# VectorE's order in the attention stage of a hybrid encoder layer: the finish of a group behind the out-projection's copy, the division of a pair behind the mLSTM work

## What was changed

A group's finish moves from the "both" steps to the "none" steps, where it stands behind the copy `pg` of the out-projection's unit. Its first part is cut in two, so that the parts go from 0 to 6 and not from 0 to 5. What GpSimd does for it, the transposition "yt" and the store of its result move with it. In the last group, items from 160 on, all steps are "third" before and after. The division of a pair, `normed`, moves from the head of its step to the end.

```diff
--- before.py
+++ after.py
@@ -663,7 +663,7 @@
                     if G >= 4:
                         third[8 * G - 3] = ("kt_f", G)
                 for og in range(16):
-                    third[8 * (og + 4) + 14] = ("yt", og)
+                    third[8 * (og + 4) + 15] = ("yt", og)
                 ada_order, wa_at, m = [], {}, 5
                 for n in range(4, 12):
                     for q in range(4 if n in (4, 5, 10, 11) else 2):
@@ -707,7 +707,7 @@
 
                 def fin_item(T):
                     kind, I = fill_at(T)
-                    return I if (kind == "third") == (I >= NI) and kind != "none" else None
+                    return I if kind == ("none" if I < NI else "third") else None
 
                 def of_item(I):
                     w, i = I // 32, I % 32
@@ -864,8 +864,8 @@
                                 load_vo(G - 4)
                         if fin_item(T) is not None and I % 8 == 1 and 4 <= I // 8 < 20:
                             load_sig(I // 8 - 4)
-                        if fin_item(T) is not None and I % 8 == 7 and 0 <= (I - 15) // 8 - 4 < 16:
-                            store_y4((I - 15) // 8 - 4)
+                        if fin_item(T) is not None and I % 8 == 0 and 0 <= I // 8 - 6 < 16:
+                            store_y4(I // 8 - 6)
 
                 def pool_stage2():
                     def load_wa(n, part):
@@ -925,10 +925,10 @@
                         I = fin_item(T)
                         if I is not None:
                             og = I // 8 - 5
-                            if 0 <= og < 16 and I % 8 == 3:
+                            if 0 <= og < 16 and I % 8 == 4:
                                 pool.wait_ge(dve_fin, 10 * og + 8)
                                 pool.tensor_tensor(out=hb[:], in0=hf[:], in1=hf[:], op=ALU.mult).then_inc(pool_hq, 1)
-                            if 0 <= og < 16 and I % 8 == 4:
+                            if 0 <= og < 16 and I % 8 == 5:
                                 pool.wait_ge(dve_fin, 10 * og + 9)
                                 pool.tensor_scalar(ssh[:], ssh[:], 1.0 / 128, EPS, op0=ALU.mult, op1=ALU.add).then_inc(pool_hq, 1)
                                 pool.wait_ge(pool_hq, 3 * og + 2)
@@ -1274,17 +1274,18 @@
                             dve.reciprocal(rr[:], rr[:]).then_inc(dve_fin, 1)
                             dve.wait_ge(dve_fin, f0 + 4)
                             dve.tensor_tensor(out=rr[:], in0=rr[:], in1=ebv, op=ALU.mult).then_inc(dve_fin, 1)
+                        elif part == 1:
                             dve.wait_ge(dve_fin, f0 + 5)
                             dve.tensor_tensor(out=hf[:], in0=H[:, :, 0, 0:128], in1=rr[:, :, 0:1].broadcast_to([128, 8, 128]), op=ALU.mult).then_inc(dve_fin, 1)
-                        elif part == 1:
+                        elif part == 2:
                             dve.tensor_tensor(out=hb[:], in0=H[:, :, 1, 0:128], in1=rr[:, :, 1:2].broadcast_to([128, 8, 128]), op=ALU.mult).then_inc(dve_fin, 1)
-                        elif part == 2:
+                        elif part == 3:
                             dve.wait_ge(dve_fin, f0 + 7)
                             dve.tensor_tensor(out=hf[:], in0=hf[:], in1=hb[:], op=ALU.add).then_inc(dve_fin, 1)
-                        elif part == 4:
+                        elif part == 5:
                             dve.wait_ge(pool_hq, 3 * og + 1)
                             dve.tensor_reduce(out=ssh[:], in_=hb[:], axis=AX.X, op=ALU.add).then_inc(dve_fin, 1)
-                        elif part == 5:
+                        elif part == 6:
                             dve.wait_ge(pool_hq, 3 * og + 3)
                             if og:
                                 dve.wait_ge(pe_yt, og)
@@ -1298,8 +1299,6 @@
                             out_copies(T // 16)
                         if T == 300:
                             dve_mk_scale(scale2, 32, gffnT, 1)
-                        if T >= 16 and T % 16 == 1:
-                            normed(T // 16 - 1)
                         if T >= T0 - 1:
                             kind, I = fill_at(T)
                             if kind == "both":
@@ -1320,6 +1319,8 @@
                                 third_step(I)
                             if fin_item(T) is not None:
                                 finish(fin_item(T))
+                        if T >= 16 and T % 16 == 1:
+                            normed(T // 16 - 1)
 
 
                 pA.close()
```

## The computation

```python
def axial_gqa_attention(q, k, v, q_g, k_g, tables):
    ...
        s = jnp.einsum('bkgqd,bksd->bkgqs', q_blk, kt).astype(jnp.float32) * scale
        p = jax.nn.softmax(s, axis=-1).astype(vt.dtype)
        return jnp.einsum('bkgqs,bksd->bkgqd', p, vt)

# mlstm_chunkwise, per chunk
        num = w_inter[..., None] * jnp.einsum('bhvd,bhtd->bhtv', C, qc) + jnp.einsum('bhts,bhsv->bhtv', s, vc)
        den = w_inter * jnp.einsum('bhd,bhtd->bht', n, qc) + jnp.sum(s, axis=-1)
        h = num / jnp.maximum(jnp.abs(den), jnp.exp(-m_t))[..., None]

# bidirectional_mlstm
    h = (h_fw + h_bw).transpose(0, 2, 1, 3)
    h = h * lax.rsqrt(jnp.mean(h * h, axis=-1, keepdims=True) + EPS)
    h = h * norm_g.astype(jnp.float32).reshape(MLSTM_HEADS, MLSTM_HEAD_DIM)
    h = h.reshape(B, S, MLSTM_WIDTH) * jax.nn.sigmoid(o_pre.astype(jnp.float32))

# reference
        mix = jnp.concatenate([y_attn, y_mem], axis=-1) @ w_out[l]
        x = x + g1[:, None, :] * mix
```

## Where the time went without the edit

| | |
|---|---|
| Time, median of 3 runs | 2487.7 us (2486.46 to 2488.13) |
| Profiled execution | 2489.7 us, span 2488.1 us on the slowest core |
| Spans of the 8 cores | 2471.4 to 2488.1 us |
| TensorE busy | 2255.7 us, 91% |
| VectorE busy | 1093.9 us, 44% |
| ScalarE busy | 1358.7 us, 55% |
| GpSimd busy | 570.8 us, 23% |
| Exponentials of attention (L1133) | 1,024, idle just before them 29.1 us, of it 26.7 us behind score matmuls (L956) |
| Mean granted TensorE clock | 0.987 |

### One profiled run, no edit

How to read it: one execution, slowest core, us unless ns; L and a number is a source line. 1 busy time by engine, 2 the same in 40 slices (tenths; PEclk the granted TensorE clock), 3 DMA queues, 4 the chain that set the end, 5 groups by cost and what they waited for, 6 DMA issues and landing times.

```text
span 2488.1 us, 55047 instructions; the slowest of 8 cores (2471.4 to 2488.1 us)
## 1 busy us (share of the span) xinstructions
PE 2255.7 (91%) x19330; PEld 1183.1 (48%) x19478; DVE 1093.9 (44%) x2096; ACT 1358.7 (55%) x1739; POOL 570.8 (23%) x872
## 2 busy tenths in 40 slices
PE   2899999888899999999898879999999999999997
PEld 1444444444555555555555434444444444444443
DVE  3566665311246556666555531515151515151512
ACT  1345554699999999999999961212121212121210
POOL 2232332111234444444332310101010101010100
PEclk9999999999999999999999989999999999999998
DMA  9733331533546654444322285353535353535241
GB/s 168 159 82 83 90 109 43 116 69 82 112 112 99 130 106 104 93 99 108 82 74 58 81 168 159 96 159 105 158 107 156 108 155 109 154 110 162 94 143 43
DMA packets 135130, 276.46 MB, mean 111 GB/s; under 512 B 16592, under 2 KB 45520, under 8 KB 132944
## 3 DMA queue, kind: packets, MB, share of 16 engines
q1 hardware_dynamic: 114464, 218.26, 31.7%
q0 software_dynamic: 20400, 54.67, 12.4%
HBM read 253.56 MB, written 68.71 MB: 130 GB/s over the span
## 4 chain that ended last, share of the span: by engine, by line
PE 56%; ACT 25%; issue 7%; DMA 6%; DVE 4%; POOL 1%; ACTq 1%; another core or an unknown queue 0%; SPq 0%; DVEq 0%; POOLq 0%
ACT s_PT L1133 22%; PE psall L1511 12%; PE psall L1517 12%; PE psall L1484 9%; PE psall L354 6%; PE psall L956 3%; PE psall L975 3%; PE psall L372 2%; DMA s_win<-w_in 2%; DMA out<-s_x2b 2%; PE psall L385 2%; PE psall L361 2%; PE psall L1463 1%; DMA s_x<-xa_s 1%; PE psall L390 1%
## 5 line engine op out<-in xcount | busy, mean ns | idle before, releaser
L1133 ACT ACTIVATE s_PT<-psall 128x1024 bf16<-128x1024 f32 x1024 | 946.0, 1091 | 29.1 <-PE psall L956 26.7
L956 PE MATMUL psall<-s_q_t,s_KT 64*128 64x512 bf16 x2048 | 403.1, 387 | 91.8 <-ACT s_PT L1133 83.5
L1563 ACT ACTIVATE s_sg<-psall 128x512 f32<-128x512 f32 x176 | 104.9, 596 | 465.6 <-PE psall L1511 465.6
L975 PE MATMUL psall<-s_Vaug,s_PT 128*128 128x65 bf16 x8192 | 344.3, 195 | 3.2 <-issue 2.8
L975 PEld LDWEIGHTS psall<-s_Vaug,s_PT 128*128 128x128 bf16 x8192 | 282.0, 98 | 121.2 <-issue 121.1
L1511 PE MATMUL psall<-s_KT,s_wgt 128*128 128x512 bf16 x1379 | 331.3, 380 | 5.7 <-ACT s_KT L1550 2.6
L1517 PE MATMUL psall<-s_KT,s_wut 128*128 128x512 bf16 x1381 | 330.4, 379 | 1.4
L1631 DVE TENSOR_TENSOR s_hid<-s_sg,psall 128x512 bf16<-128x512 f32 x176 | 120.8, 688 | 452.7 <-PE psall L1517 452.7
L1484 PE MATMUL psall<-s_wdT,s_hid 128*128 128x512 bf16 x1375 | 307.4, 379 | 8.3 <-DVE s_x2b L1605 5.7
L1511 PEld LDWEIGHTS psall<-s_KT,s_wgt 128*128 128x128 bf16 x1408 | 137.6, 98 | 172.4 <-issue 8.6
L1484 PEld LDWEIGHTS psall<-s_wdT,s_hid 128*128 128x128 bf16 x1408 | 137.0, 98 | 172.5 <-issue 9.4
(11 more groups left out here) (182 smaller groups left out, 2708.1 us busy)
## 6 DMA issues: line engine op xcount, KB each, us to landing
s_wgt<-wg_s SPq DMA_DIRECT2D x176, 256.0 KB, 2.8
s_wut<-wu_s SPq DMA_DIRECT2D x176, 256.0 KB, 2.7
s_xt<-x SPq DMA_DIRECT2D x36, 512.0 KB, 9.1
s_xt<-xa_s SPq DMA_DIRECT2D x26, 512.0 KB, 6.6
s_xt<-w_ada POOLq DMA_DIRECT2D x32, 256.0 KB, 5.4
s_QK<-qk_s SPq DMA_DIRECT2D x32, 256.0 KB, 4.7
out<-s_Osb POOLq DMA_DIRECT2D x16, 512.0 KB, 3.3
out<-s_x2b POOLq DMA_DIRECT2D x16, 512.0 KB, 4.0
```

Of the source, the lines that this page charges most:

```text
L956: mm = pe.matmul(ps[2 * sl + e][:, :], KT[hp:hp + 64, kt * 128:(kt + 1) * 128], q_t[qb % 2][hp:hp + 64, pr, :], start=True, stop=True)
L975: mm = pe.matmul(ps[4 + 2 * e][:, qs * 65:(qs + 1) * 65], PT[g % 6][:, e * 512 + qs * 128:e * 512 + (qs + 1) * 128], Vaug[:, kt, e, :], st ...
L1133: act.activation(out=PT[g % 6][:], in_=psall[:, sl * 1024:(sl + 1) * 1024], func=AF.Exp, scale=0.125).then_inc(act_exp, 1)
L1563: act.activation(out=sg[n % 2][:], in_=ps[2 * (j % 2)][:, :], func=AF.Silu).then_inc(act_sg, 1)
```

## A guess before measuring

ScalarE's exponentials were taken to bound the attention stage, with only 29.1 us of idle time to win. Eight stalling groups at about 2.1 us gave 17 us: 2488 - 17 = 2471 us, range 2465 to 2480.

## Timing with the edit

The kernel now needs 0.54% less time.

| | before | after |
|---|---|---|
| Time, median of 5 runs each | 2487.7 us (four at 2486.46 to 2488.13, one at 2715.1) | 2473.44 us (2472.51 to 2476.35) |
| Ratio, 95% interval | | 0.9946 (0.9934 to 0.9959) |
| Spans of the 8 cores, profiled run | 2471.4 to 2488.1 us | 2460.3 to 2471.8 us |
| Idle before the 1,024 exponentials, slowest core | 29.1 us | 15.8 us |
| Idle before those between 690 and 1440 us, median of the 8 cores | 23.5 us | 8.3 us |

By the medians, then, the stage behind attention begins 16.0 us earlier, and the spans are 14.2 us shorter.

The account below looks back on a forecast made before the run.

Parts of the forecast that it names:

- What bounds the stage: Attention stage: ScalarE's back-to-back exponentials, about 0.92 us each, set the pace; only their 29.1 us of idle time can be won.
- The main cause: Attention groups: the finish's first part stands ahead of copy s_pg, whose bank TensorE awaits ten times, 12.2 us.
- The price of one stall: Attention stage: ScalarE idles about 2.1 us per stalling group; eight of sixteen groups counted, so 17 us.
- The division: Attention stage: the pair's division moves out of the way of the mLSTM's copies; no size of its own given.
- The split: Finish's long first part cut in two, removing what held the copy; slack behind, a unit once in three 1.84 us steps.
- The way to the other side: First part and division delay the next transposition's copy: 1 us for each of 31 pairs, 2502 us; chance of slower 0.03.

## Review

### Why the prediction was right, and where its sum was off

The forecast was 2471 us, 17 us less; measured were 2473.44 us, 14.3 us less.

**What bounds the stage: right.** It was said that ScalarE's exponentials set the pace, so that only their idle time can be won. By the medians of the 8 cores, between 690 and 1440 us, that idle time fell from 23.5 to 8.3 us, 15.2 us less; the next stage began 16.0 us earlier and the span was 14.2 us shorter. The slowest cores of the two profiled executions differ by more, 16.3 us, of which only 11.3 us were won by the start of the feed-forward stage (1479.5 and 1468.2 us); there TensorE's wait for s_x2b, 5.7 us on the one and 0.4 us on the other, is a difference between cores, since another core of the kernel after has 4.6 us of it too. VectorE's busy time didn't fall (1093.9 us before, 1102.6 us after). The Trainium skill, "Perfetto Trace Analysis", section "Optimization Strategy", says to look for the gaps of the engine that limits a regime and for what blocks it there; this case's trace agrees: over the whole kernel TensorE is busiest (91%), but between 1186.42 and 1322.60 us of the trace before, 148 exponentials filled ScalarE without a stop.

**The main cause: right.** The place of the finish is what counts. It was said that the finish's operations stood ahead of the copy that frees the out-projection's PSUM bank, and that TensorE, waiting for that bank, made the exponentials' scores late. With one line changed, so that the finish comes behind that copy, the median span of the cores with an undisturbed clock fell from 2477.2 to 2467.6 us, 9.6 of the 14.7 us that the whole change gave on that chip (8.1 of 16.8 us by the executions in which every core's clock was undisturbed). TensorE's waits for this copy, 13.8 us in the trace before (7.9 ahead of a pair's transposition, 4.3 ahead of a key's, 1.6 ahead of a piece of the modulation), are gone in the trace after.

**The price of one stall: right in size, wrong in count.** The sum took eight groups, each stalled by the first part, at 2.1 us of ScalarE's time; no row gave the eight. On the slowest core before, the first part stalled six (five waits ahead of a pair's transposition, one ahead of the modulation), and ScalarE's stops behind them come to 11.5 us, 1.9 us each. The other five of TensorE's waits came from a later part, the 1.21 us reduction, which the forecast did not name: four of them, of 0.93 to 1.17 us, with the pair's division of about 1 us between it and the copy, and these cost ScalarE 2.8 us; the fifth, of 0.30 us, cost it nothing. Together that is 14.3 us and not 17. The forecast came as near as it did partly by luck: these small stops, not in the sum, made up for some of the groups that it had too many. Three of ScalarE's stops on that core, two behind a first part (1.16 and 1.39 us) and one behind reduction and division (0.56 us), and TensorE's wait ahead of the modulation:

```profile
1050.52 1.02 ACT L1133 ACTIVATE s_PT<-psall 128x1024 bf16<-128x1024 f32 x1 [1.16 <-PE psall L956]
1142.69 1.02 ACT L1133 ACTIVATE s_PT<-psall 128x1024 bf16<-128x1024 f32 x1 [1.39 <-PE psall L956]
1166.84 18.72 ACT L1133 ACTIVATE s_PT<-psall 128x1024 bf16<-128x1024 f32 x20 [0.56 <-PE psall L956]
```

```profile
PE psall L1065 <- DVE s_pg L1318: 1.6, 1, 1.6
```

**The division: wrong in what it held up.** It was said to stand in the way of the mLSTM's copies. With the division alone moved to the end of its step, TensorE's waits for the out-projection's copy ahead of a key's transposition went from 4.3 to 0.3 us and the median span of the undisturbed cores fell by 5.25 us; with the finish moved and the division put back, nothing was lost (15.6 us under the kernel before, and 14.7 us for the whole change). So the division was in the way of this same copy, together with the reduction, and either move heals it.

**The split: right that it is part of the gain.** With the first part behind the copy but in one piece of about 3.1 us, those cores were 8.1 us under the kernel before, against 15.6 us on the same chip with the split and only the division put back, and 14.7 us for the whole change on another chip. The exponentials' idle time was 12.1 us and not 7.8 us, since the part then held up the copy of the next unit. The reason given, slack because a unit of the out-projection comes once in three steps, was wrong: another unit's copy is due one step later. In the trace after, the copy s_yst starts 2.06 us behind s_pg (955.62 and 953.56 us), which leaves room for the first part of about 1.7 us and not for one of 3.1. Whether the split alone, with the finish left ahead of the copy, would have given some of the gain was not tested.

**What the sum lacked: a cost and a leak.** The transposition of y, one item later, now puts its 1.28 us copy right ahead of a new group's first item. TensorE waits there for 3.8 + 2.7 us on the slowest core, and ScalarE loses about 0.33 us in most groups. The other way, TensorE's wait of 2.10 us for the last group's s_hn, behind which ScalarE stood idle for 1.89 us, shrank to 0.3 us, but that idle time lay behind the last point that counts: the chain that ends last leaves the exponentials there and goes on through the last group's finish and its store to the loads of the next stage. The chain of the kernel after shows it:

```profile
1414.02 1.29 DVE s_y L1244
1415.37 3.64 DMA mix_s<-s_y
1422.40 1.18 SPq L1392
1424.75 35.20 DMA s_x<-xa_s
1460.04 1.24 DVE s_x L1582
```

The load takes 35.30 us before and 35.20 us after, and only starts earlier. With the transposition of y alone moved the idle time fell by 3.7 us and the cores' median by 0.65 us. That the end's share of the idle time is lost by this chain is read from the traces; no run took it apart from the cost at the group's first item.

**The way to the other side: it came only without the split.** It was feared that the first part and the division, now ahead of the next transposition's copy, would hold TensorE for 1 us at each of 31 pairs. With the first part unsplit TensorE did wait there, but five times and 3.8 us in all; with the split it did not. With the division at the end of its step the idle time didn't rise in any run. A likely reason, not tested, is that VectorE has time to spare before s_pg: it stood waiting for the out-projection's matmuls there 91 times in the trace after, 42 times before.

### What to carry to other kernels

Where an in-order engine has both a copy that frees another engine's bank and background work, put the copy first and let each piece of background work end before the next copy is due; here pieces of 1.2 and 1.7 us fitted and one of 3.1 us did not. Two pieces that do little harm alone can make the copy late together in the few steps where their periods meet, so try each fix alone before adding gains. Count stalls by who waited for what, not by how often the suspect runs.

### What the runs showed of the hardware

A stall can cost more than its own length. In the kernel before, TensorE, which had been busy for 11.24 of 11.50 us, stood still for 1.85 us in the group at 957 us; the windows of that stretch (us, busy time and count of each engine, granted clock, DMA share, GB/s) show the granted clock at about half behind it:

```profile
956.50:958.40 1.90, 0.06 (x2) 0.02 (x1) 1.56 (x2) 1.29 (x2) 0.03 (x1) 0.97 0.53 86
958.40:961.80 3.40, 3.39 (x31) 2.11 (x31) 0.50 (x2) 1.32 (x2) 0.69 (x1) 0.51 0.01 2
961.80:966.00 4.20, 3.69 (x56) 2.16 (x55) 2.86 (x7) 4.20 (x5) 2.83 (x4) 1.00 0.01 4
```

The score matmuls took 0.61 us for a pair there in place of 0.39, and ScalarE, which had lost 1.90 us, lost another 0.79. A clock of 0.51 is the lower of the two levels, 1.2 GHz of 2.4. The Trainium skill, "TensorE: Matmul & The Clock Gate", section "What's actually happening", says that a gate sets TensorE's clock by how busy it has been recently, with 1.2 GHz as the idle and 2.4 GHz as the busy level; the two levels of this trace agree. In the stretch from 956 to 966 us of the kernel after, the granted clock is 1.00 throughout.

The length of the stop alone does not decide it. Of the six long waits for s_pg, those of 1.85, 1.53 and 1.76 us had the lower clock behind them; those of 1.59, 1.58 and 1.21 us had 1.00. Here are the stretches behind the wait of 1.59 us, and from 1.7 us behind the end of that of 1.53 us on:

```profile
770.66:772.40 1.74, 1.74 (x27) 1.13 (x28) 0.42 (x1) 0.87 (x1) 0.72 (x1) 1.00 0.01 5
1051.40:1053.00 1.60, 1.60 (x10) 0.67 (x8) 0.66 (x3) 1.17 (x2) 0.00 (x0) 0.50 0.29 70
```

TensorE also has stops that no instruction explains ("issue"), at the same place of the program and of a different length on each core. Around 680 us, behind the fourteenth of sixteen matmuls of L975, it stood for 1.00 us on core 4 of the kernel before and for 2.65 us on core 0 of both kernels, and not at all on core 4 after:

```profile
681.12 0.27 PE L975 MATMUL psall<-s_Vaug,s_PT 128*128 128x65 bf16 x2 [2.65 <-issue]
```

ScalarE lost 2.86 us behind it. Core 0 was the slowest core of that run, but core 7, with a stop of the same length, was not (2468.2 us), so the stop does not explain it by itself. What TensorE waits for there no run shows.
